# Second feed-forward matrix by seven half-size block products

### What does this kernel compute?

```python
for l in range(DEPTH):                       # DEPTH = 2
    ...
    x = x + jnp.einsum('bse,ed->bsd', mixed, w_o[l])
    h = rmsnorm_2(x, mlp_norm[l])
    u = jnp.square(jax.nn.relu(jnp.einsum('bsd,df->bsf', h, w_ff1[l])))
    x = x + jnp.einsum('bsf,fd->bsd', u, w_ff2[l])
return rmsnorm_2(x, final_norm)
```

### What was edited?

The second matrix's two tiles of one pair (256 output features) and 512 tokens are taken as 2 x 2 blocks of half size, and the four block products of each are replaced by seven products of sums of blocks (Winograd's form of Strassen's method). The inner dimension's blocks are even and odd tiles of 128, the tokens' are 256 and 256. VectorE makes the sums of tokens and of weights and their low halves; ScalarE makes the high halves and copies the first product within PSUM, so that the following products add to it; VectorE adds the parts to `xT` in five additions from PSUM per pair, of 256 or 512 elements. In all blocks but the last of a layer GpSimd makes the low half of one quarter of the weights for pairs 1 to 3. Each product is 4 x 3 matmuls of 128x128 by 256 columns. Two of the seven begin with one matmul of 512 columns, which opens a neighbouring product too, and one extra matmul opens the bank for the copied product. The first matrix stays as it was. A few buffers were moved in SBUF to make room. The diff, cut:

```diff
@@ -307,13 +331,35 @@
         def w_slot(w, t, k):
             return w[:, t % 4, :].rearrange("p (k n) -> p k n", k=k)
+        def blocks_of(w, t):
+            return w[:, t % 4:t % 4 + 2, :].rearrange("p a (h n) -> p (a h) n", h=2)
+        def quarters(t):
+            return raw[:, t // 2 % 2, :].rearrange("p (k j i c) -> p j i k c", k=4, j=2, i=2)
+        def corners(t):
+            return raw[:, t // 2 % 2, :].rearrange("p (k y c) -> p y k c", k=4, y=4)[:, 0::3]
...
+        def strip(q):
+            first = plan["ff", 0][1] % 2
+            return U[:, first, 0:256], U[:, 1 - first, 0:256], Z[:, 1024 * (q % 2):1024 * (q % 2) + 1024], T[:, 0:256]
...
@@ -536,6 +582,19 @@
                     before = [w for w in plan["pool"] if w["kind"] == "out"][0]["r"] if s == 2 else plan["ff", 0][1]
                     pool.wait_ge(result_taken, before)
                     pool.dma_start(cs, rope_table).then_inc(cs_landed, 16)
+                if s in (4, 6):
+                    l = (s - 4) // 2
+                    t0, r0 = plan["ff", l]
+                    with pool.Fori(0, BLOCKS - 1) as b:
+                        for q in range(1, 4):
+                            t = t0 + 8 + 2 * q
+                            pool.wait_ge(raw_landed[t // 2 % 2], b * 64 + 16 * (t // 4 + 1))
+                            pool.wait_ge(hi_done, b * 16 + (t + 2))
+                            pool.wait_ge(lo_done, b * 16 + lo_count(t))
+                            pool.wait_ge(psum_done, b * 16 + (r0 + 8 + 2 * q))
+                            hi, lo_ = four(blocks_of(WH, t)[:, 2]), four(blocks_of(WL, t)[:, 2])
+                            g.tensor_tensor(lo_, quarters(t)[:, 1, 1], hi.bitcast(F32), ALU.subtract).then_inc(lo_done, 1)
...
@@ -887,18 +946,87 @@
                 loop_r[0] = r0 - t0
                 def ff_block(b, first=False, last=False):
-                    for i in range(16):
-                        if t0 + 16 * (BLOCKS - 1) + i + 2 < LAST_T or not last:
+                    for i in range(8):
+                        if i < 6:
                             conv(t0 + i + 2, b)
+                        elif i == 6:
+                            first_halves_hi(t0 + 8, b, (psum_done, b * 16 + (r0 + 6)))
+                            sums_hi_of(0, b, 0)
+                        else:
+                            sums_hi_of(0, b, 1)
+                            sums_hi_of(0, b, 2)
+                            last_quarter_hi(t0 + 8, b, r0 + 6)
                         if first and i == 0:
                             stat(plan["ff_stat", l])
-                        if i < 8:
-                            act.wait_ge(result_taken, b * 16 + (r0 + i + 1))
-                            a.activation(sq[:, i % 2, :], tb[:, i % 2, :], ACT.Square).then_inc(relu_squared, 1)
-                            a.activation(XH[:, i, :], tb[:, i % 2, :], ACT.Square).then_inc(second_hi_ready, 1)
-                        elif last:
-
-                            prep(G_ATTN + 8 * (l + 1) if l < DEPTH - 1 else None, i - 8, r0 + 16 * b + i, dst=MH)
+                        kp = i // 2
+                        act.wait_ge(result_taken, b * 16 + (r0 + i + 1))
+                        a.activation(sq[:, i % 2, :], tb[:, i % 2, :], ACT.Square).then_inc(relu_squared, 1)
+                        if i % 2 == 0:
+                            act.wait_ge(token_sums, b * 12 + (w0 + 3 * kp + 1))
+                            a.activation(XH[:, i, :], sq[:, 0, :], ACT.Copy).then_inc(second_hi_ready, 1)
+                        else:
+                            a.activation(XH[:, i, :], tb[:, 1, :], ACT.Square).then_inc(second_hi_ready, 1)
+                            act.wait_ge(token_sums, b * 12 + (w0 + 3 * kp + 3))
+                            a.activation(TH[:, kp, :], token_raw[:, kp, :], ACT.Copy).then_inc(token_hi, 1)
+                    for q in range(4):
+                        t = t0 + 8 + 2 * q
+                        chain_copy(q, b, 0)
+                        if q < 3:
+                            sums_hi_of(q + 1, b, 0)
+                            sums_hi_of(q + 1, b, 1)
+                            first_halves_hi(t + 2, b, (psum_done, b * 16 + (r0 + 8 + 2 * q)))
+                            chain_copy(q, b, 1)
+                            sums_hi_of(q + 1, b, 2)
+                            last_quarter_hi(t + 2, b, r0 + 8 + 2 * q)
+                        else:
+                            if not last or t + 16 * (BLOCKS - 1) + 2 < LAST_T:
+                                conv(t + 2, b)
+                            chain_copy(q, b, 1)
+                            if not last or t + 16 * (BLOCKS - 1) + 2 < LAST_T:
+                                conv(t + 3, b)
+                        if last and q:
+                            for kt in (2 * q - 2, 2 * q - 1):
+                                prep(G_ATTN + 8 * (l + 1) if l < DEPTH - 1 else None, kt, r0 + 16 * b + 8 + kt, dst=MH)
+                    if last:
+                        for kt in (6, 7):
+                            prep(G_ATTN + 8 * (l + 1) if l < DEPTH - 1 else None, kt, r0 + 16 * b + 8 + kt, dst=MH)
...
+                def sums_hi_of(q, b, i):
+                    t = t0 + 8 + 2 * q
+                    act.wait_ge(weight_sums, b * 12 + (w0 + 3 * q + i + 1))
+                    if i == 0:
+                        dst, src = EH[:, q % 2, 0:1024], sums_raw[:, q % 2, 0:1024]
+                    elif i == 1:
+                        dst, src = EH[:, q % 2, 1024:1536], sums_raw[:, q % 2, 1024:1536]
+                    else:
+                        dst, src = blocks_of(WH, t)[:, 3], fourth_raw[:]
...
+                def chain_copy(q, b, i):
+                    p1, u, z, _ = strip(q)
+                    act.wait_ge(chain_done, b * 8 + (c0 + 2 * q + i + 1))
+                    if i == 0:
+                        dst, src = u, p1
+                    else:
+                        dst = z.rearrange("p (a h n) -> p a h n", a=2, h=2)[:, :, 1]
+                        src = u.unsqueeze(1).broadcast_to([P, 2, 256])
+                    a.activation(dst, src, ACT.Copy).then_inc(chain_copied, 1)
...
@@ -1477,27 +1605,184 @@
                 m0 = count["mh"]
+                def corner_sums(q, b):
+                    t = t0 + 8 + 2 * q
+                    dve.wait_ge(raw_landed[t // 2 % 2], b * 64 + 16 * (t // 4 + 1))
+                    if q >= 2:
+                        dve.wait_ge(psum_done, b * 16 + (r0 + 8 + 2 * q - 2))
+                    shared = quarters(t)[:, 0, 1].unsqueeze(1).broadcast_to([P, 2, 4, P])
+                    out_ = sums_raw[:, q % 2, 0:1024].rearrange("p (j k c) -> p j k c", j=2, k=4)
+                    v.tensor_tensor(out_, corners(t), shared, ALU.subtract).then_inc(weight_sums, 1)
...
+                def third_sum(q, b):
+                    t = t0 + 8 + 2 * q
+                    dve.wait_ge(weight_sums, b * 12 + (w0 + 3 * q + 1))
+                    v.tensor_tensor(four(sums_raw[:, q % 2, 1024:1536]), four(sums_raw[:, q % 2, 512:1024]), quarters(t)[:, 0, 0],
+                                    ALU.add).then_inc(weight_sums, 1)
...
+                def fourth_sum(q, b):
+                    t = t0 + 8 + 2 * q
+                    dve.wait_ge(weight_sums, b * 12 + (w0 + 3 * q + 2))
+                    v.tensor_tensor(four(fourth_raw[:]), quarters(t)[:, 1, 0], four(sums_raw[:, q % 2, 1024:1536]),
+                                    ALU.subtract).then_inc(weight_sums, 1)
...
+                def first_halves_lo(q, b):
+                    t = t0 + 8 + 2 * q
+                    dve.wait_ge(hi_done, b * 16 + (t + 1))
+                    if q == 0:
+                        dve.wait_ge(psum_done, b * 16 + (r0 + 6))
+                    elif q == 1:
+                        dve.wait_ge(psum_done, b * 16 + (r0 + 8))
+                    hi, lo_ = (blocks_of(w, t)[:, 0:2].rearrange("p j (k c) -> p j k c", k=4) for w in (WH, WL))
+                    v.tensor_tensor(lo_, quarters(t)[:, :, 0], hi.bitcast(F32), ALU.subtract).then_inc(lo_done, 1)
...
+                def sums_lo_of(q, b, i):
+                    t = t0 + 8 + 2 * q
+                    if i == 0:
+                        dve.wait_ge(sums_hi, b * 12 + (w0 + 3 * q + 2))
+                        dve.wait_ge(weight_sums, b * 12 + (w0 + 3 * q + 3))
+                        hi, lo_, src = EH[:, q % 2, :], EL[:, q % 2, :], sums_raw[:, q % 2, :]
+                    else:
+                        dve.wait_ge(sums_hi, b * 12 + (w0 + 3 * q + 3))
+                        hi, lo_, src = blocks_of(WH, t)[:, 3], blocks_of(WL, t)[:, 3], fourth_raw[:]
+                    v.tensor_tensor(lo_, src, hi.bitcast(F32), ALU.subtract).then_inc(sums_lo, 1)
...
+                def last_quarter_lo(q, b):
+                    t = t0 + 8 + 2 * q
+                    dve.wait_ge(hi_done, b * 16 + (t + 2))
+                    if q >= 2:
+                        dve.wait_ge(psum_done, b * 16 + (r0 + 8 + 2 * q - 2))
```

(268 more changed lines are left out.)

2 lines of the change are left out of this document (1 added, 1 removed).

### What does the profiler show before the change?

One profiled execution on the slowest core, in us unless ns is written; L12 is line 12 of the kernel. 1 busy time (PEld: TensorE's weight loads), 2 busy tenths in 40 slices (PEclk: granted clock), 3 DMA queues, 4 the chain that ended last, 5 costly groups with the idle time before them and its releaser, 6 DMA issues.

```text
span 1588.9 us, 20931 instructions
## 1 busy us (share of the span) xinstructions
PE 1547.0 (97%) x7877; PEld 1263.9 (80%) x7877; DVE 896.3 (56%) x1498; ACT 697.8 (44%) x1185; POOL 158.1 (10%) x128
## 2 busy tenths in 40 slices
PE   7899999999999999999999999999999999999998
PEld 7676888877778788888888888778788888888886
DVE  5676557566866775534344345666876534344343
ACT  4355533545463774423223234563774423223232
POOL 3000222023000223000000002000223000000001
PEclk9999999999999999999999999999999999999999
DMA  5211232323211212233323232211212233233231
GB/s 171 71 33 54 80 107 80 106 95 105 80 54 62 71 55 82 95 102 107 98 87 106 79 106 89 97 52 55 66 55 91 81 106 104 89 99 106 79 106 53
DMA packets 127286, 135.62 MB, mean 85 GB/s; under 512 B 2458, under 2 KB 120804, under 8 KB 127204
## 3 DMA queue, kind: packets, MB, share of 16 engines
q1 hardware_dynamic: 126048, 133.18, 25.9%
q0 software_dynamic: 288, 1.05, 0.2%
q10 hardware_dynamic: 868, 0.31, 0.2%
HBM read 132.43 MB, written 2.10 MB: 85 GB/s over the span
## 4 chain that ended last, share of the span: by engine, by line
PE 81%; DVE 8%; ACT 4%; issue 4%; POOL 1%; DVEq 0%; ACTq 0%; POOLq 0%
PE U L1537 23%; PE U L1539 22%; PE U L1538 22%; PE U L1582 2%; PE U L1583 2%; PE U L1584 2%; PE Z L1715 1%; DVE pr L993 1%; PE Z L1730 1%; PE O L1782 1%; PE T L1755 1%; ACT tb L754 1%; PE O L1767 1%; PE Z L1641 1%; DVE WL L942 1%
## 5 line engine op out<-in xcount | busy, mean ns | idle before, releaser
L1537 PE MATMUL U<-XH,WL 128*128 128x512 f32 x976 | 386.4, 396 | 1.9 <-issue 1.9
L1539 PE MATMUL U<-XH,WH 128*128 128x512 f32 x976 | 380.5, 390 | 0.0
L1538 PE MATMUL U<-XL,WH 128*128 128x512 f32 x976 | 380.0, 389 | 0.0
L1537 PE MATMUL U<-MH,WL 128*128 128x512 f32 x848 | 336.8, 397 | 3.3 <-DVE tb L1398 1.7
L942 DVE TENSOR_TENSOR WL<-raw,WH 128x1024 fp32r<-128x1024 f32 x229 | 292.5, 1277 | 74.1 <-ACT WH L579 60.4
L579 ACT ACTIVATE WH<-raw 128x1024 fp32r<-128x1024 f32 x245 | 255.8, 1049 | 177.4 <-PE U L1539 171.1
L1539 PE MATMUL U<-MH,WH 128*128 128x512 f32 x848 | 330.6, 390 | 0.0
L1538 PE MATMUL U<-ML,WH 128*128 128x512 f32 x848 | 330.3, 389 | 0.0
L1537 PEld LDWEIGHTS U<-XH,WL 128*128 128x128 f32 x976 | 183.4, 188 | 45.0 <-issue 8.7
L1539 PEld LDWEIGHTS U<-XH,WH 128*128 128x128 f32 x976 | 183.2, 188 | 38.7
L1538 PEld LDWEIGHTS U<-XL,WH 128*128 128x128 f32 x976 | 183.6, 188 | 36.2 <-issue 0.2
(11 more groups left out here) (221 smaller groups left out, 1672.6 us busy)
## 6 DMA issues: line engine op xcount, KB each, us to landing
raw<-in_w_ff SPq DMA_DIRECT2D x64, 1024.0 KB, 5.3
raw<-in_w_in SPq DMA_DIRECT2D x24, 1024.0 KB, 5.1
raw<-in_attn_w_in SPq DMA_DIRECT2D x9, 1024.0 KB, 5.1
raw<-in_pool_w_in SPq DMA_DIRECT2D x8, 1024.0 KB, 5.4
raw<-in_w_o SPq DMA_DIRECT2D x8, 1024.0 KB, 5.0
raw<-in_attn_w_out SPq DMA_DIRECT2D x4, 1024.0 KB, 5.0
raw<-in_pool_w_out SPq DMA_DIRECT2D x4, 1024.0 KB, 4.9
xin<-in_x SPq DMA_DIRECT2D x2, 1024.0 KB, 6.4
```

Of the source, the lines that this page charges most:

```text
L1537: mm(o, wl, xh, start=first, stop=False, **kw)
L1538: mm(o, wh, xl, start=False, stop=False, **kw)
L1539: return mm(o, wh, xh, start=False, stop=last, **kw)
```

### How long did it take before?

| | |
|---|---|
| time, median of 3 | 1589.47 us |
| the profiled execution's own time | 1590.67 us |
| its span in the profile | 1588.9 us |
| TensorE matmul (PE) busy | 1547.0 us, 97% |
| VectorE (DVE) busy | 896.3 us, 56% |
| ScalarE (ACT) busy | 697.8 us, 44% |
| GpSimd (POOL) busy | 158.1 us, 10% |
| mean granted clock of TensorE | 0.997 |

### Faster or slower?

Change in run time: +3.4%.

The kernel after takes 1644.3 us (median of 4 runs, 1642.78 to 1644.57), the one before 1589.33 us (median of 4). The ratio is 1.0339, with a 95% interval of 1.0324 to 1.0355: 55 us slower. The profiled execution has a span of 1642.6 us (before 1588.9), and the mean granted clock of TensorE fell from 0.997 to 0.979.

What follows compares the result with a forecast made beforehand. The prediction took TensorE to bound the kernel in the feed-forward stage. Its terms summed as 1589.5 - 15 + 18 + 8 + 4 = 1604 us; it forecast 1603 us, with a range of 1585 to 1620.

Steps and rivals of the forecast that it cites:

- The gain: Second matrix: a pair of tiles costs 10.41 us instead of 10.88, 0.47 us less; over 32 pairs 15 us.
- The turn itself: Turn to the second matrix: TensorE waits about 1.4 us for a low half, then another 0.8; 18 us in eight turns.
- VectorE's lateness: Second matrix: VectorE's sums for the first pair come late and push the second, some 1 us per turn, 8 us.
- The layer ends: The last pair of each layer ends with five additions in a row, 4 us in all.

### Why was the prediction wrong?

The prediction said slower, 1603 us with a range of 1585 to 1620; the kernel took 1644.3. The direction was right, and the gain and the waits of the turn itself were sized well; the cost of VectorE's lateness was sized far too small, because the prediction did not look for it in the first matrix, where it arises.

The main cause of the 55 us: VectorE reaches the turn from the first to the second matrix 3.5 us too late, because ScalarE makes the token sums' high half ahead of the next weight tile's high half, and both engines work in the order written. VectorE then needs 11.75 us for two tiles that TensorE makes in 10.88. With nothing changed but this order on ScalarE the kernel took 1613.3 us: 31 us back. The Trainium skill, on the page "TensorE: Matmul & The Clock Gate", section "Architectural detail: the array is 16× 32×32, not 1× 128×128", calls the queues of ScalarE and VectorE strict first in, first out. The trace agrees: ScalarE stood idle for 1.43 us with the weight tile's copy behind the token sums' copy, and VectorE for 1.86 us per two tiles; once written first, the weight tile's copy started 1.5 us ahead of the other.

- The gain. The prediction gave a pair 10.41 us instead of 10.88, 15 us in 32 pairs. Measured is 10.39 us; this held.
- The turn itself. The prediction put 1.4 us on the wait for the last token tile's low half (its own rows give 1.3) and 0.8 us on the low halves behind it, 18 us in eight turns. With ScalarE's order changed and the first pair's weight sums left out in six of the eight turns (1609.4 us), the last eviction came on time in these six, and the two waits cost 1.30 and 0.86 us. This held too; in the kernel after they are hidden in longer ones. Some 0.8 us more per turn stood in no term: 0.33 us of waiting for ScalarE's copy within PSUM, and slower starts behind each wait.
- VectorE's lateness: the step that failed. The prediction weighed VectorE's busy times against TensorE's only in the second matrix, found them just below (8 to 9.5 us of 10.4 per pair), and charged only 8 us: "the sums for the first pair come late and push the second, some 1 us per turn". The load was read rightly, 8.8 us of 10.39 in the trace, and the second pair is not pushed at all. The tiles of the first matrix, into which the change puts the token sums, it put at nothing, and there the lateness arises: the eviction of the last first-matrix tile starts 3.74 us after TensorE's first matmul of the second matrix, where the kernel before has 0.20. VectorE is busy for only 7.4 us in two of these tiles, below TensorE's 10.88; the waits of VectorE for ScalarE, 0.70 us three times, 0.26 and 1.86 us, stretch the round to 11.75. Against the 8 us charged, the order on ScalarE alone was worth 31 us. Leaving out the first pair's weight sums in six of eight turns gave back 14 us (1630.1 us), and only 4 us once the order was mended (1609.4 against 1613.3): the sums hurt mostly because VectorE was already behind.
- The clock. The prediction had no term for it. After the gaps of a turn the granted clock drops to half (1.2 of 2.4 GHz), and in the eight turns 149 matmuls of 256 columns come every 0.213 us instead of 0.120, about 14 us in the trace. Most of this is not an extra cost: with matmuls that nobody reads in the gaps the clock stayed at 1.00 at the turns, and the kernel took 1640.9 us, 3.4 us less (some 2.4 us more, by estimate, were lost to the filling itself), because TensorE then waits for VectorE's last low half. The Trainium skill, on the page "TensorE: Matmul & The Clock Gate", section "What's actually happening", says that half rate is the default state and that activity releases it. The trace agrees in part: 0.56 to 0.59 was granted in the 4 us behind a turn, and 1.00 again once the matmuls had followed each other without a gap; but TensorE was not idle ahead of the fall, it had worked with gaps.
- The layer ends. The prediction put 4 us on them. Measured are 3.1 us at the end of the first of the two layers (the next matmul starts 3.30 us after the last instead of 0.23), 1.6 us of half clock behind that, and 1.6 us at the end of the program: 6.3 us.

By stages of the trace the account closes: the eight second-matrix stages together are 41 us longer than before (their four pairs' gain already taken off), the first matrix of each layer's first block 2.8 us, twice, where TensorE waits for late evictions before the turn, and the layer ends 6.3 us; that is 53 of the 53.7 us by which the span grew. With only ScalarE's order changed the span is 22.2 us above the kernel before. By the trace of that run 14.4 us of it lie in the eight second-matrix stages and 7.6 us at the layer ends, where the half clock lasted longer; the first matrix takes what it took before. No run changed the layer ends, so what causes their part is not shown.

### What carries over to other kernels?

Two engines that hand work back and forth in order can have a period that is longer than either's busy time: walk through the hand-overs of one round, with the waits, before calling an engine's load below the limit. The busy share alone was no guide here: VectorE kept up where it was busy for 8.8 us of 10.39, and fell behind where it was busy for 7.4 us of 11.75. Where an in-order engine has a copy whose input comes late and another whose input is already there, the second goes first; here that one move was worth 31 us. A saving in the steady part of a loop (0.5 us per pair) is easily lost at its turns, where less work is left to cover the same chain: count both per round.

### What did the runs show of the hardware?

In the kernel after, TensorE's clock fell to half at all eight turns, with three gaps of 1.1 to 1.3, 1.8 and 1.8 us and a few matmuls between them, though no single idle time at a turn was longer than 1.7 us. With ScalarE's order changed it stayed at full rate at the six turns with two gaps of about 1.8 and 0.9 us; of the two turns that had a third gap of 0.6 us ahead of these, it fell at one and not at the other.

A shorter matmul costs more than its share: 512 columns 0.227 us, 256 columns 0.120 us from start to start, so by these two about 0.013 us each are fixed. And behind a wait the second matmul starts later than usual after the first: in the kernel after 0.22 us instead of 0.12, at the granted clock of 1.00.
